# Hybrid attention and state-space layer: one plan table that orders weight units and small steps anew

## The diff under test

`STEPS`, `OWN_BEHIND`, `PE_DELAY` and `small_steps()` give way to one table, `PLAN`, with a line for each unit in the order of `WORK` and the small steps behind it. All-token units now stand at 0, 9, 13, 21 (u) and 30, 39, 47, 65 (kv), the key unit at 51; y comes behind 54. `LOAD_AHEAD` puts the load of each ahead of its place. They may now also use the early slot and the last slots. The power tables are written in two phases: angles go straight into `powers`, and each of the four exponentials has a buffer of its own, so an `Exp` no longer waits for the products of the one before. u is copied out right behind u3 (it was four places later). Logits stand behind three m2 units (they stood behind one place), top-k over places 59 to 68, and all attention steps behind the glu unit at 69. The parameters of the state space are made in two steps (`params`, `rates`) at the start.

```diff
-OWN_BEHIND = (4, 7, 3, 10, 5, 12, 11, 7)
-PE_DELAY = (0, 1, 2, 3, 7, 3, 1, 3)
-SPLIT_AHEAD = (6, 5, 5, 4, 7, 3, 4, 2, 7)
-ROWS_AHEAD = (5, 3, 3, 7)
-STEPS = {"first": ("first", 0, (0, 0, 0, 2, 3),
-             ("own_sum", "heads", "angles", "tables", "params")),
...
-         "powers": ("first", 0, (8, 9, 13, 13, 19, 19, 21, 24, 24),
-             ("vd0", "vm0 vd1", "vs0", "vm1 vd2", "vs1", "vm2 vd3", "vs2", "vm3", "vs3")),
-         "ssm": ("u", 0, (0, 4, 9, 10, 11, 11, 12, 13, 13, 17, 19, 19, 20, 25, 26, 26, 29),
-             ("sums", "u_out", "V0 V1", "V2 V3", "V4 V5", "V6 V7", "b_make", "c_make", "b_turn0 b_turn1", "state", "u_turn", "wave", "bu0 bu1",
-              "bu2 bu3", "z0", "z1", "y")),
...
+PLAN = (
+    "u params rates", "qidx", "qidx angles", "qidx", "qidx", "qidx own_sum", "qidx vd0 tables vm0 heads", "qidx", "qidx", "u qidx_out",
+    "q vs0 qidx_turn", "q", "q vd1", "u", "q vm1 vd2 vs1", "q", "q q_out", "q", "q vm2", "ag sums vs2", "ag vd3", "u u_out vm3", "ag", "ag", "ag",
+    "ag", "ag", "ag vs3 V0 V1", "sg V2 q_turn", "sg", "kv V3 V4 ag_out", "sg b_make", "sg V5", "m0 c_make V6", "m0 sg_out",
+    "m0 V7 b_turn0 b_turn1 state", "m0", "m0 u_turn", "m0 sg_turn", "kv wave bu0", "m0", "m0 bu1", "m1 bu2", "m1", "m1", "m1 bu3 m0_out", "m1 z0",
+    "kv m1_out keys_raw", "m1", "m1 z1", "m1", "key", "m2 key_turn", "m2", "m2 kidx_turn y logit0 logit1", "m2 logit2 logit3 logit4 logit5",
+    "m2 logit6 logit7", "m2 fold", "m2", "m2 topk0 topk1", "m3 topk2 topk3", "m3 m2_out topk4", "m3", "m3", "m3 topk5", "kv topk6 kv_out", "m3", "m3",
+    "m3 topk7 bias k_turn0 k_turn1", "glu m3_out score0 score1 turn0 score2 score3 turn1 pv0 turn2 pv1 turn3 pv2 pv3 glu_out a_turn", "so0", "so0",
...
+LOAD_AHEAD = (0, 8, 2, 7, 6, 7, 3, 1, 0)
+SPLIT_AHEAD = (6, 7, 3, 8, 9, 6, 5, 4, 5)
+ROWS_AHEAD = (5, 2, 4, 8)
+SPARE = 0
...
-        n = free.index(min(free[:RING] if unit in SPLITS else free))
+        n = min((i for i in range(len(free)) if unit not in SPLITS or not RING < i <= RING + LATE_SLOTS),
+                key=lambda i: free[i] - (SPARE if i >= RING and unit != LOAD[0] else 0))
...
                     elif job[:2] == "vm":
                         c = int(job[2:])
                         wait_full(act, job + "_z")
-                        if c:
-                            act.wait_ge(powers_ready, c)
-                        go(mag_c[:, :], scratch_of(job + "_z")[:, :], ACT.Exp).then_inc(read_of(job + "_z"), 1)
+                        if c == 0:
+                            act.wait_ge(tables_ready, 1)
+                        go(mags[c][:, :], scratch_of(job + "_z")[:, :], ACT.Exp).then_inc(read_of(job + "_z"), 1)
...
-                        go(sin, turn_f[:, :], ACT.Sin, scale=-2 * PI)
-                        go(cos, turn_a[:, :], ACT.Sin, scale=-2 * PI, bias=small[:, HALF_PI:HALF_PI + 1]).then_inc(waves_done, 1)
+                        go(sin, sin, ACT.Sin, scale=-2 * PI)
+                        go(cos, cos, ACT.Sin, scale=-2 * PI, bias=small[:, HALF_PI:HALF_PI + 1]).then_inc(waves_done, 1)
...
                     elif job == "kv_out":
                         wait_stream(act, "kv")
-
+                        act.wait_ge(x_ready, 1)
```

More of the change, by code:

```diff
@@ L63 @@
            ("ao0", 4, 2, 512), ("ao1", 4, 2, 512), ("wo0", 8, 2, 512), ("wo1", 4, 4, 256), ("wo2", 4, 4, 256)]
-BANKED = [s for s, *_ in STREAMS]
 SHAPE = {s: (n, k, w) for s, n, k, w in STREAMS}
@@ L68 @@
 OWN_FIRST = 0
-OWN_BEHIND = (4, 7, 3, 10, 5, 12, 11, 7)
-PE_DELAY = (0, 1, 2, 3, 7, 3, 1, 3)
-SPLIT_AHEAD = (6, 5, 5, 4, 7, 3, 4, 2, 7)
-ROWS_AHEAD = (5, 3, 3, 7)
-STEPS = {"first": ("first", 0, (0, 0, 0, 2, 3),
-             ("own_sum", "heads", "angles", "tables", "params")),
[L75 to L78, removed]
-         "powers": ("first", 0, (8, 9, 13, 13, 19, 19, 21, 24, 24),
[4 rows of a table removed]
-         "keys": ("key", 0, (1, 2, 4, 4, 4, 4, 4, 5, 8, 8, 8, 8, 8, 9, 11, 11),
[4 rows of a table removed]
+PLAN = (
+    "u params rates", "qidx", "qidx angles", "qidx", "qidx", "qidx own_sum", "qidx vd0 tables vm0 heads", "qidx", "qidx", "u qidx_out",
[8 rows of a table added]
+LOAD_AHEAD = (0, 8, 2, 7, 6, 7, 3, 1, 0)
+SPLIT_AHEAD = (6, 7, 3, 8, 9, 6, 5, 4, 5)
+ROWS_AHEAD = (5, 2, 4, 8)
+SPARE = 0
 OUT_PARTS = ((0, 512), (512, 256), (768, 256))
@@ L95, in orders @@
 def orders():
[L97 to L108, removed]
+    count, work, after = {}, [], []
+    for line in PLAN:
+        stream, *jobs = line.split()
+        count[stream] = count.get(stream, -1) + 1
+        work.append((stream, count[stream]))
+        after.append(jobs)
+    load = list(work)
+    for unit, ahead in zip(WINDOW + [("key", 0)], LOAD_AHEAD):
+        at = load.index(unit)
+        load.remove(unit)
+        load.insert(max(at - ahead, 0), unit)
+    return load, work, after
+LOAD, WORK, AFTER = orders()
+BANKED = [s for s, i in WORK if i == 0 and s not in ("u", "kv")]
 WORK_AT = {unit: i for i, unit in enumerate(WORK)}
@@ L117, in last_of, with step_of @@
     return max(i for (s, _), i in WORK_AT.items() if s == stream)
-def step_of(chain, job):
-    stream, _, offsets, jobs = STEPS[chain]
-    return (0 if stream == "first" else last_of(stream)) + offsets[jobs.index(job)]
+def step_of(job):
+    return next(i for i, jobs in enumerate(AFTER) if job in jobs)
 U_OUT = last_of("u")
-Y_AT = step_of("ssm", "y")
+Y_AT = step_of("y")
 def slots():
@@ L151 @@
 SLOT, BEHIND, TURN = slots()
[L154 to L179, removed]
 SCRATCH = ("own_sum", "sums", "key_turn", "kidx_turn", "heads", "qidx_turn", *(f"logit{j}" for j in range(8)), "fold", "q_turn", "u_turn",
@@ L372, in hybrid_kernel @@
         rot_tmp = new("rot_tmp", [2, 8 * HEAD_HALF])
-        ang_t, ang_kt, mag_c, turn_f, turn_a = (at(n, kv_at + 2 * KB * i, [512]) for i, n in enumerate(
-            ("ang_t", "ang_kt", "mag_c", "turn_f", "turn_a")))
+        ang_t, ang_kt, ang_s = (at(n, kv_at + 2 * KB * i, [512]) for i, n in enumerate(("ang_t", "ang_kt", "ang_s")))
+        mags = [at(f"mag_{c}", kv_at + KB * place, [512]) for c, place in enumerate((0, 2, 4, 10))]
         diag = at("diag", gates_at, [2, 2, 512], F32R)
@@ L381, in hybrid_kernel @@
         early_slot = at("early_slot", u_tok_at, [UNIT])
+        early_lo = at("early_lo", u_tok_at, [UNIT], F32R)
         a_tok = at("a_tok", qiT_at, [HEAD_PAIRS, HD])
@@ L389, in hybrid_kernel @@
         last_ring = at("last_ring", powers_at, [LAST_SLOTS, UNIT])
+        last_lo = at("last_lo", powers_at, [LAST_SLOTS, UNIT], F32R)
         moment = at("moment", gates_at, [2, PAIRS, BLOCKS, GCH])
@@ L473, in slot_at, with low_at @@
             return late_ring[:, n, :] if n < LATE_SLOTS else last_ring[:, n - LATE_SLOTS, :]
+        def low_at(n):
+            if n < RING:
+                return ring_lo[:, n, :]
+            return early_lo[:, :] if n == RING else last_lo[:, n - RING - 1 - LATE_SLOTS, :]
         def w_count(p):
@@ L559, in _ @@
                 elif stream == "key":
-                    sp.dma_start(ring[:, SLOT[n], 0:KD * IDX_DIM], w_key).then_inc(unit_loaded[SLOT[n]], 16)
+                    sp.dma_start(slot_at(SLOT[n])[:, 0:KD * IDX_DIM], w_key).then_inc(unit_loaded[SLOT[n]], 16)
                 elif n == len(LOAD) - 1:
@@ L682, in window_unit @@
                         mm(into, x_hi[:, row, tok], w_hi[:, here], start=row == 0, stop=False)
-                        mm(into, x_hi[:, row, tok], ring_lo[:, slot, here], start=False, stop=False)
+                        mm(into, x_hi[:, row, tok], low_at(slot)[:, here], start=False, stop=False)
                         last = mm(into, x_lo[:, row, tok], w_hi[:, here], start=False, stop=row == KD - 1)
@@ L890, in split_high @@
                 n = split_width(p)
-                high, w = w_hi[:, 0:n], ring[:, slot_of(unit), 0:n]
+                high, w = w_hi[:, 0:n], slot_at(slot_of(unit))[:, 0:n]
                 if p == KEY_AT:
@@ L955, in _ @@
                         go(cos_sin[:, 1, :, :].rearrange("p a f -> p (a f)"), ang_t[:, 0:n], ACT.Sin)
-                        go(cos_sin[:, 0, :, :].rearrange("p a f -> p (a f)"), mag_c[:, 0:n], ACT.Sin, scale=-1.0,
+                        go(cos_sin[:, 0, :, :].rearrange("p a f -> p (a f)"), ang_s[:, 0:n], ACT.Sin, scale=-1.0,
                            bias=small[:, HALF_PI:HALF_PI + 1]).then_inc(tables_ready, 1)
@@ L962, in _ @@
                         wait_full(act, job)
+                        wait_full(act, f"bu{QUADS - 1}")
                         act.wait_ge(rstd_ready, 2)
@@ L991, in _ @@
                         wait_full(act, job)
+                        if j == 0:
+                            act.wait_ge(x_ready, 1)
                         if j >= 2:
@@ L1126, in split_low @@
                 dve.wait_ge(w_high, w_count(p))
-                high, low, w = w_hi[:, 0:n], ring_lo[:, slot, 0:n], ring[:, slot, 0:n]
+                high, low, w = w_hi[:, 0:n], low_at(slot)[:, 0:n], slot_at(slot)[:, 0:n]
                 if p == KEY_AT:
```

(15 more changed lines are left out.)

## The program it belongs to

```python
def hybrid_layer(x, ...):                     # x: 1 x 512 x 2048, float32
    h = rms_norm(x, g_norm)
    q, k, v, att_gate, q_idx, k_idx, w_idx, u, ssm_gate, merge = split(h @ w_in)
    # q, k, q_idx, k_idx are rotated; an indexer picks top-128 keys of each query
    score = sum_h relu(q_idx @ k_idx.T / 8) * w_idx      # masked by chunks of 64 tokens
    att = softmax_over_selected(q @ k.T) @ v
    y_a = (att * silu(att_gate)) @ w_att_out
    s = gelu(s5_ssm(u, a_re, a_im, log_dt, b, c, d_skip))   # diagonal complex scan over tokens
    s = s * sigmoid(s @ w_glu + b_glu)
    y_b = (s * silu(ssm_gate)) @ w_ssm_out
    g = sigmoid(merge + b_merge)
    return x + (g[0] * y_a + g[1] * y_b) @ w_out
# last: rms_norm(result, g_final)
```

## Baseline

| | before |
|---|---|
| device time, median of 3 | 345.96 us (345.35 to 346.76) |
| span of the profiled execution, slowest core | 350.3 us (cores 341.4 to 350.3) |
| TensorE busy | 311.9 us (89%) |
| VectorE / ScalarE busy | 180.0 / 113.3 us |
| HBM read | 107.42 MB, 308 GB/s over the span |
| granted TensorE clock, die 0 / die 1 | 0.976 / 0.969 |

### Profiler output for the unedited kernel

How to read it: one execution, slowest core, us unless ns; L and a number is a source line. 1 busy time by engine, 2 the same in 40 slices (tenths; PEclk the granted TensorE clock), 3 DMA queues, 4 the chain that set the end, 5 groups by cost and what they waited for, 6 DMA issues and landing times.

```text
span 350.3 us, 4323 instructions; the slowest of 8 cores (341.4 to 350.3 us)
## 1 busy us (share of the span) xinstructions
PE 311.9 (89%) x1714; PEld 171.2 (49%) x1714; DVE 180.0 (51%) x381; ACT 113.3 (32%) x181; POOL 9.2 (3%) x22
## 2 busy tenths in 40 slices
PE   0897899799999699999998879899997989999774
PEld 0682473274773277766435545332663663343442
DVE  3822878878803443089848950456998421310001
ACT  3721922868236814210610220540030730000021
POOL 0020000000000100001010000000000200000000
PEclk9999899999999989999999989959999999999998
DMA  7999999999999999895999866999989999999992
GB/s 204 320 324 332 329 342 324 322 332 327 341 319 307 322 328 342 286 309 190 309 316 346 287 230 250 325 298 342 302 318 301 327 340 334 344 338 341 345 369 97
DMA packets 17876, 108.23 MB, mean 309 GB/s; under 512 B 2368, under 2 KB 4032, under 8 KB 5696
## 3 DMA queue, kind: packets, MB, share of 16 engines
q1 hardware_dynamic: 17040, 107.16, 92.5%
q0 software_dynamic: 672, 0.58, 0.6%
q10 hardware_dynamic: 144, 0.21, 0.2%
HBM read 107.42 MB, written 0.52 MB: 308 GB/s over the span
## 4 chain that ended last, share of the span: by engine, by line
PE 52%; DMA 32%; DVE 8%; SPq 3%; issue 2%; ACT 1%; ACTq 0%
DMA ring<-in_w_units 24%; PE bank L654 23%; DMA early_slot<-in_w_units 8%; PE window L682 5%; PE window L684 5%; PE window L683 5%; DVE score_in L1212 3%; DVE top L1211 3%; PE scratch L766 3%; PE scratch L617 1%; PE bank L696 1%; SPq L566 1%; PE window L798 1%; PE window L811 1%; PE bank L711 1%
## 5 line engine op out<-in xcount | busy, mean ns | idle before, releaser
L654 PE MATMUL bank<-ring,x_own_fm 128*64 128x512 f32 (+1 forms) x464 | 104.2, 593 | 11.0 <-DMA ring<-in_w_units 11.0
L654 PEld LDWEIGHTS bank<-ring,x_own_fm 128*64 128x64 f32 x464 | 32.4, 142 | 69.8 <-issue 55.3
L682 PE MATMUL window<-w_hi,x_hi 128*128 128x512 f32 x128 | 51.9, 405 | 10.1 <-DVE x_lo L1182 10.1
L683 PE MATMUL window<-ring_lo,x_hi 128*128 128x512 f32 x128 | 51.0, 399 | 0.0
L684 PE MATMUL window<-w_hi,x_lo 128*128 128x512 f32 x128 | 50.9, 397 | 0.0
L682 PEld LDWEIGHTS window<-w_hi,x_hi 128*128 128x128 f32 x128 | 24.8, 194 | 20.0 <-issue 13.3
L1130 DVE TENSOR_TENSOR ring_lo<-ring,w_hi 128x2048 fp32r<-128x2048 f32 x7 | 16.0, 2291 | 34.2 <-ACT w_hi L894 34.2
L684 PEld LDWEIGHTS window<-w_hi,x_lo 128*128 128x128 f32 x128 | 24.7, 193 | 5.4
L683 PEld LDWEIGHTS window<-ring_lo,x_hi 128*128 128x128 f32 x128 | 24.8, 194 | 5.0
L894 ACT ACTIVATE w_hi<-ring 128x2048 fp32r<-128x2048 f32 (+1 forms) x8 | 14.4, 1803 | 29.0 <-DMA ring<-in_w_units 15.1
L1520 DVE TENSOR_TENSOR res<-bank,g_row 128x256 f32<-128x256 f32 (+1 forms) x3 | 1.5, 513 | 30.5 <-ACT squares_out L1099 30.5
(11 more groups left out here) (308 smaller groups left out, 392.0 us busy)
## 6 DMA issues: line engine op xcount, KB each, us to landing
ring<-in_w_units SPq DMA_DIRECT2D x75, 1024.0 KB, 16.8
late_ring<-in_w_units SPq DMA_DIRECT2D x8, 1024.0 KB, 18.5
early_slot<-in_w_units SPq DMA_DIRECT2D x6, 1024.0 KB, 20.4
last_ring<-in_w_units SPq DMA_DIRECT2D x6, 1024.0 KB, 12.5
x_raw<-in_x_rest SPq DMA_DIRECT2D x6, 448.0 KB, 20.3
ring<-in_w_units SPq DMA_DIRECT2D x4, 256.0 KB, 8.1
last_ring<-in_w_units SPq DMA_DIRECT2D x2, 512.0 KB, 28.7
x_raw_first<-in_x_rest SPq DMA_DIRECT2D x2, 448.0 KB, 7.9
```

Of the source, the lines that this page charges most:

```text
L654: last = mm(bank[OWN * half:OWN * half + OWN, 0:width], stationary(stream, row), w[:, k, width * half:width * half + width], start=row == ...
L682: mm(into, x_hi[:, row, tok], w_hi[:, here], start=row == 0, stop=False)
L683: mm(into, x_hi[:, row, tok], ring_lo[:, slot, here], start=False, stop=False)
```

## Timing with the edit

Faster: a run takes 1.2% less time than it did.

The kernel after takes 341.76 us (median of 4 runs, 341.28 to 342.19), the kernel before 345.75 us in the same rounds; the ratio is 0.9877, with a 95% interval of 0.9858 to 0.9896. That is about 4.2 us less by the ratio. In the runs of either kernel the time is 1.8 us more than the span of its slowest core.

A forecast was written before the change was run, and what follows sets the result against it. The prediction took weight loads, held back behind closely spaced all-token units, as the bound. It summed 3 us from the middle, 2 us behind it and perhaps 1 us from the clock to 340.5 us, between 334.5 and 346.

The forecast's parts named there:

- What bounds the kernel, and what the plan changes: Weight loads wait for buffers TensorE frees; close all-token units starve them, about 25 us lost; spacing them gives part back.
- The work of TensorE itself stays the same: Whole kernel: the plan moves units without changing TensorE's own work, 311.9 us busy.
- perhaps 1 us from fewer low-clock stretches: TensorE's clock: fewer stretches at low clock, perhaps 1 us gained.
- The middle: Up to the key unit: it ends near 212 us instead of 222, loads held back about 17 us instead of 20.
- The y step moves later, part of the gain is given back: y from place 49 to 54: early and two last slots come free later, costing part of the gain, no size given.
- Behind the key unit: Behind y, after the key unit: loads stream, with perhaps 2 us less of stalls.
- The start is even: Start: u1 is loaded ahead of eight own units and TensorE idles about as long, so no gain or loss.
- The tail is untouched: End of the kernel: the last units still follow the last load, no change.
- The other side, 349 us: kv1, kv2, key, then y keep seven slots until place 54; loads lose 20 us plus 3; slower overall had 0.09.

## Review

### Why the prediction was right, and which steps of it missed

**What bounds the kernel, and what the plan changes: shown.** The prediction said that the weight loads are held back while TensorE works on all-token units that stand too close. From 100 to 180 us the kernel after loads 26.5 MB where the kernel before loads 24.7, and with the four kv units alone put back to their old places it loads 24.0 MB and takes 347.67 us, 1.0041 of the kernel before. So the spacing is necessary for all of the gain. It is the main cause of the 4.2 us, with one condition, below.

**"The work of TensorE itself stays the same", and "perhaps 1 us from fewer low-clock stretches": the step that failed in size.** The prediction counted 3 us for the spacing, 2 us for fewer stalls of the loads behind it, 6 us in all with the 1 us for the clock, and treated the places of the small steps as nearly neutral. They are not. With kv0 to kv2 spaced and nothing else, the kernel before still took 1.0008 of its time, although it had 1.2 MB more between 100 and 180 us. Its clock fell at the eight bunched logits: three cores without a stretch at half clock there had spans of 335.9 to 339.3 us, five with 10.2 to 13.7 us of it 340.9 to 344.7 us. The parts added up like this, each against the kernel before in the same rounds, on three chips:

| in the kernel before, changed alone | ratio (95%) |
|---|---|
| kv0 to kv2 spaced | 1.0008 (0.9967 to 1.0048) |
| logits spread | 0.9967 (0.9934 to 1.0000) |
| both | 0.9953 (0.9925 to 0.9981) |
| all kv units, logits, top-k and attention steps | 0.9926 (0.9894 to 0.9957) |
| the whole change | 0.9877 (0.9858 to 0.9896) |

From the first row to the fourth kv3 moves by three places and the rest that moves is small steps, and that is worth 0.8%, or 2.8 us. What the clock adds to the gain can be bounded from spans. Cores of the kernel before at a mean clock of 0.985 or more average 339.5 to 339.9 us, the others 342.0 to 342.7. In the kernel after every core is at 0.985 or more, and they average 338.6 us on one chip and 337.5 on another. At like clock the gain is thus 0.9 to 2.4 us, and 1.8 to 3.3 us of the 4.2 go with the clock and with how far the slowest core stands above the mean (3.0 to 3.7 us in four sets of runs of the kernel before, 1.35 in the kernel after). The split is of spans that were sorted by clock, not an experiment. By it the prediction's 5 us for bytes was 2.6 to 4.1 us too much and its 1 us for the clock 0.8 to 2.3 us too little; that the forecast of 340.5 us lies only 1.3 us from the measured 341.76 is in part luck.

**The middle: right in its difference.** The key unit was to end 10 us sooner, near 212 in place of 222 us. It ends at 201 to 204 us, where it ended at 208 to 216: 9.6 us sooner on average, and both about 10 us earlier than said. From 100 to 210 us the kernel after loads 35.1 MB against 34.2, which is 2.6 us at 340 GB/s, where 3 us were forecast. The prediction also said that the whole span of the kernel before lost about 25 us of loading; by its own 316 us and the span of 350.3 us it is 34. Its sum does not use that number.

**"The y step moves later, part of the gain is given back": not shown.** With y put behind the key unit, which frees three slots some 7 us sooner, the cores average 337.7 us, inside the 337.5 to 338.6 us of the kernel after on two chips, and no more is loaded at 220 us.

**Behind the key unit: right in sign, for another reason.** The prediction put 2 us there, as loads would stream. From 210 to 300 us the kernel after loads 30.4 MB, the two cores of before with no low clock at the logits 29.8 MB (1.8 us at 340 GB/s), the others 28.8 MB (4.9 us). But the kernel before with only its logits spread over three units also loads 30.4 MB there, and with only kv0 to kv2 spaced 29.7 MB. These microseconds come with the logits and not with the spacing.

**The start is even: right for loads, incomplete for the clock.** u1 begins at 48 to 51 us in place of 40 to 42, u3 ends 2.5 us later, and at 100 us 32.2 MB are loaded against 31.6 in the profile of before and 32.4 in that of a kernel with the same start. But the kernel before had 3.4 to 6.8 us at half clock near 35 us on every core, behind a wait of 3.35 to 6.1 us for a load. In the kernel after that wait is spread over single units, at most 2.0 us each, and one core of eight has 3.4 us at half clock there. With the middle and the back of the plan moved alone the kernel took 343.71 us, on another chip, and its gain was 1.6 us short of the whole. What is left for that is the start, the power tables, the late y, the copy of the raw keys and the slots open to all-token units; none of them was isolated but y.

**The tail is untouched: right.** The last group of units starts 9.0 us before the end in the kernel before and 9.3 us in the kernel after.

**The other side, 349 us, did not come.** It was that slots held until the late y would starve the loads. That cost showed once, when all eight logits were put ahead of the unit that releases y's slots: 1.7 MB less at 240 us, and the cores averaged 342.7 us against 337.5. A long time came in a way that the prediction did not have: with all four kv units spaced and the small steps left, kv3's split (the making of the high and low part of its weights) stood on ScalarE behind a step that waited 21.1 us for VectorE's top-k, TensorE waited 9.7 us, and the cores averaged 346.6 us against 341.3. The Trainium skill (TensorE: Matmul & The Clock Gate, section "Architectural detail: the array is 16× 32×32, not 1× 128×128") says that ScalarE and VectorE take their instructions strictly in order; the trace agrees, with that sigmoid at 247.13 us and the split right behind it at 247.66.

The same page of the Trainium skill (section "What's actually happening") has the clock at one of two levels, with the low one as the default that activity releases. In the profiles of the kernels before and after the rows agree on the levels: every stretch is granted either 1.0 or 0.5, and an own unit takes 1.94 us at one and 3.44 us at the other. In four other profiled executions they do not, as pairs of cores have stretches at 0.81.

### What to carry to other kernels

Where loads wait for buffers that a heavy unit holds, count how many light units give back its time (here 8 us by about seven) and place them evenly; but look then, on every engine, at what each in-order queue now meets first, as one late step cost more than the spacing gave. Read the spans of all cores with their clocks, not only the slowest: cores of the same run, with and without a half-clock stretch, hint at what a wait costs beyond its length (several of them: in the profile of before, one core with the 10.2 us stretch was 1.5 us shorter than one without). Compare two profiles first where the programs are the same: here the kernel before was 0.7 MB behind its twin at 100 us, a third of the lead read off at 180 us. Test a part both alone and taken out of the whole, since here taking it out lost everything and adding it alone brought nothing.

### What the runs showed of the hardware

Some waits of TensorE of 2 to 6 us cost more than themselves. Around waits of 3.35 to 6.1 us (a load, near 35 us in the kernel before), behind waits of 2.1 to 2.75 us with the serial logits right after them (five cores of the kernel with kv0 to kv2 spaced), and around one of 5.5 us (rotated keys, near 260 us, in the kernel with spacing and spread logits), the records show 3.4 to 13.7 us at half clock (1.2 GHz). Ahead of y in the kernel before, waits of 2.56 to 3.28 us on three cores were followed by 3.4 us of it, and waits of 1.92 to 2.43 us on the other five by none. Waits of 0.3 to 2.0 us between single units in the start of the kernel after were followed by none on seven of eight cores. The clock also fell in a dependent chain with short waits: the logits' own waits on core 5 of before were 0.78 and 0.65 us, and 10.2 us at half clock began in them.

The same program does not fall everywhere. Core 2 of before has the same waits of 0.78 and 0.65 us at the logits and stays at full clock; with kv0 to kv2 spaced, a wait of 2.13 us on one core was followed by half clock and one of 2.24 us on another was not. The stretch at the logits came on six cores of before and not on two, so how long the slowest core takes is partly a matter of which of eight falls.

In four of the profiled executions one or two pairs of neighbouring cores were granted 0.81 for 63 to 160 us in sum, while the other pair of the same die never was. In a run of the kernel after, two pairs with 160 us of it had spans of 361 to 364 us, and the other four cores 335 to 339.
